# A float32 trunk of two layers: where and when the first two weight chunks after a norm are split

## The edit

The first two chunks after a norm get a place of their own (`ahead_place`): spent tiles of `uh` and `ul`, the rows of the feed-forward's input that the down projection has finished with, instead of the two slots of `wh` and `wl`. Their casts wait for an earlier chunk (`ahead_free`). The tables move the casts and subtractions: the first piece is now cast ahead of the squares of half 0, the second between them; the subtractions come after the first residual tile is taken and after the fold. In the latent phase, `first_pair` takes row k of both chunks before row k+1 (it took all rows of one chunk, then all of the other), and the scaled tiles lead by two and not four.

```diff
         def casts_among(ph):
-            return {4: {0: [(16, 0)], 2: [(16, 1)], DT: [(17, 0)], DT + 1: [(17, 1)]}, 2: {-1: [(9, 0), (9, 1)]},
-                    1: {2: [(5, 0)], 4: [(5, 1)]}}[len(ph["rows"])]
+            return {4: {"first": [(16, 0)], "between": [(16, 1)], -1: [(17, 0)], 3: [(17, 1)]}, 2: {-1: [(9, 0), (9, 1)]},
+                    1: {"first": [(5, 0)], "between": [(5, 1)]}}[len(ph["rows"])]
         def rests_among(ph):
-            return {4: {0: [(16, 0)], 2: [(16, 1)], DT: [(17, 0)], DT + 1: [(17, 1)]}, 2: {-1: [(9, 0)], DT: [(9, 1)]},
-                    1: {DT - 1: [(5, 0)], DT: [(5, 1)]}}[len(ph["rows"])]
+            return {4: {"taken": [(16, 0)], "folded": [(16, 1)], 0: [(17, 0)], DT: [(17, 1)]}, 2: {-1: [(9, 0)], 3: [(9, 1)]},
+                    1: {"taken": [(5, 0)], "folded": [(5, 1)]}}[len(ph["rows"])]
+        def ahead_place(ph, s):
+            hi, lo = ((ul, 4 * s), (ul, 8 + 4 * s)) if len(ph["rows"]) == 2 else ((uh, 4 * s), (ul, 4 * s))
+            return tuple(flat(t[:, a:a + 4, :]).rearrange("p (k c) -> p k c", c=CW) for t, a in (hi, lo))
+        def ahead_free(ph):
+            return 2 * ph["q"] + {4: chunks(ph) - 2, 2: 2, 1: 1}[len(ph["rows"])]
...
# ScalarE: split, half_squares, norm
-                act.wait_ge(chunk_done, 2 * pair + s - 1)
+                act.wait_ge(chunk_done, ahead_free(ahead) if ahead else 2 * pair + s - 1)
+                w_hi = ahead_place(ahead, s)[0] if ahead else wh[:, s]
...
-            def half_squares(ph, half):
+            def half_squares(ph, half, between=None):
                 before = ph["before"]
                 for t in range(2):
+                    if t and between:
+                        between()
                     act.wait_ge(evac[half], 2 * (before[("sa", "sb")[half]] + 2 - half) + t + 1)
...
+                    casts("first")
+                    if T == TOK:
+                        half_squares(ph, 0, lambda: casts("between"))
...
# VectorE: take_half, norm
+                    if t == 0 and taken:
+                        taken()
...
                     if T == TOK:
-                        take_half(ph, 0)
+                        take_half(ph, 0, lambda: rests("taken"))
                         fold_half(ph, 0)
+                        rests("folded")
...
-                    for k in range(4):
+                    lead = 4 if T == TOK else 2
+                    for k in range(lead):
                         scaled_tile(0, k)
...
# TensorE: first_pair, the latent branch
                 if norm["T"] == LAT:
-                    for s in range(2):
-                        for k in range(DT):
+                    for k in range(DT):
+                        pe.wait_ge((x_even, x_odd)[k % 2], norm["xp"] + k // 2 + 1)
+                        for s in range(2):
                             piece(2 * ph["q"] + s, k)
-                            pe.wait_ge((x_even, x_odd)[k % 2], norm["xp"] + k // 2 + 1)
```

More of the change, by code:

```diff
@@ L564, in split_chunk, with split @@
                 chunk = 2 * ph["q"] + m
-                split(chunk // 2, chunk % 2, rows=chunk_rows(ph, m), late=chunk >= 2 * late_pair, pieces=pieces)
-            def split(pair, s, rows=DT, late=False, pieces=(0, 1)):
-                act.wait_ge(chunk_done, 2 * pair + s - 1)
+                split(chunk // 2, chunk % 2, rows=chunk_rows(ph, m), late=chunk >= 2 * late_pair, pieces=pieces,
+                      ahead=ph if m >= chunks(ph) else None)
+            def split(pair, s, rows=DT, late=False, pieces=(0, 1), ahead=None):
+                act.wait_ge(chunk_done, ahead_free(ahead) if ahead else 2 * pair + s - 1)
+                w_hi = ahead_place(ahead, s)[0] if ahead else wh[:, s]
                 for p in pieces:
@@ L571, in split @@
                     act.wait_ge(raw_landed[slot], 16 * raw_count(late, pair, s))
-                    nc.scalar.copy(flat(wh[:, s, k0:k0 + part_rows]), raw[:, slot, 0:part_rows * CW]).then_inc(hi_ready, 1)
+                    nc.scalar.copy(flat(w_hi[:, k0:k0 + part_rows]), raw[:, slot, 0:part_rows * CW]).then_inc(hi_ready, 1)
             def tile_done(set_use, s, t, n):
@@ L675, in half_tile @@
                                              bias=modT[:, m0 + k, half:half + 1]).then_inc(x_hi_done, 1)
-                    if T == TOK:
-                        half_squares(ph, 0)
-                    act.wait_ge(unit_ready, units_of(ph["L"], 3 * ph["sub"] + 1))
                     def casts(k):
@@ L681, in casts @@
                             split_chunk(before, m, (p,))
+                    casts("first")
+                    if T == TOK:
+                        half_squares(ph, 0, lambda: casts("between"))
+                    act.wait_ge(unit_ready, units_of(ph["L"], 3 * ph["sub"] + 1))
                     casts(-1)
@@ L857, in rest_chunk, with rest @@
                 chunk = 2 * ph["q"] + m
-                rest(chunk, chunk % 2, rows=chunk_rows(ph, m), late=chunk >= 2 * late_pair, pieces=pieces)
-            def rest(chunk, s, rows=DT, late=False, pieces=(0, 1)):
+                rest(chunk, chunk % 2, rows=chunk_rows(ph, m), late=chunk >= 2 * late_pair, pieces=pieces,
+                     ahead=ph if m >= chunks(ph) else None)
+            def rest(chunk, s, rows=DT, late=False, pieces=(0, 1), ahead=None):
+                w_hi, w_lo = ahead_place(ahead, s) if ahead else (wh[:, s], wl[:, s])
                 for p in pieces:
@@ L863, in rest @@
                     dve.wait_ge(hi_ready, 2 * chunk + p + 1)
-                    nc.vector.tensor_tensor(flat(wl[:, s, cut]), raw[:, raw_slot(late, s, p), 0:part_rows * CW],
-                                            flat(wh[:, s, cut].bitcast(F32)), ALU.subtract).then_inc(lo_ready, 1)
+                    nc.vector.tensor_tensor(flat(w_lo[:, cut]), raw[:, raw_slot(late, s, p), 0:part_rows * CW],
+                                            flat(w_hi[:, cut].bitcast(F32)), ALU.subtract).then_inc(lo_ready, 1)
             def start_piece(p, s):
@@ L908, in fold, with take_half @@
                 nc.vector.tensor_tensor(ssq[:, cut], ssq[:, cut], tmp[:, t, cut], ALU.add).then_inc(sq_folded, 1)
-            def take_half(ph, half):
+            def take_half(ph, half, taken=None):
                 before, cut = ph["before"], slice(half * LAT, (half + 1) * LAT)
@@ L1113, in _ @@
                         x_lo(0, k)
[L1114 to L1117, removed]
+                        if k + lead < DT:
+                            scaled_tile(0, k + lead)
                     if T == TOK:
@@ L1617, in first_pair @@
                 norm = ph["before"]
+                ahead = [ahead_place(norm["before"], s) for s in range(2)]
                 if norm["T"] == LAT:
-                    for s in range(2):
-                        for k in range(DT):
+                    for k in range(DT):
+                        pe.wait_ge((x_even, x_odd)[k % 2], norm["xp"] + k // 2 + 1)
+                        for s in range(2):
                             piece(2 * ph["q"] + s, k)
-                            pe.wait_ge((x_even, x_odd)[k % 2], norm["xp"] + k // 2 + 1)
                             for t in range(2):
@@ L1626, in first_pair @@
                                 cut = slice(t * P, (t + 1) * P)
-                                ins = products_beside(pt[:, 2 * s + t, :], wh[:, s, k, cut], wl[:, s, k, cut], xh[:, k, :],
+                                ins = products_beside(pt[:, 2 * s + t, :], ahead[s][0][:, k, cut], ahead[s][1][:, k, cut], xh[:, k, :],
                                                       k == 0, k == DT - 1)
@@ L1641, in first_pair @@
                                     claim(s, (ph["sa"], ph["sb"])[s], t)
-                                for w in (wh, wl):
-                                    nc.tensor.matmul(pt[:, 2 * s + t, cut], w[:, s, k, t * P:(t + 1) * P], xh[:, k, cut],
-                                                     start=(k == 0 and w is wh), stop=False)
+                                for n, w in enumerate(ahead[s]):
+                                    nc.tensor.matmul(pt[:, 2 * s + t, cut], w[:, k, t * P:(t + 1) * P], xh[:, k, cut],
+                                                     start=(k == 0 and n == 0), stop=False)
                             pe.wait_ge((x_even, x_odd)[k % 2], norm["xp"] + half * DT // 2 + k // 2 + 1)
                             for t in range(2):
-                                ins = nc.tensor.matmul(pt[:, 2 * s + t, cut], wh[:, s, k, t * P:(t + 1) * P], xl[:, k, cut],
+                                ins = nc.tensor.matmul(pt[:, 2 * s + t, cut], ahead[s][0][:, k, t * P:(t + 1) * P], xl[:, k, cut],
                                                        start=False, stop=(k == DT - 1))
```

## The program it belongs to

```python
def _modulate(h, shift, scale):
    return _rms(h) * (1.0 + scale) + shift
def _swiglu(h, w13, w2):
    a, b = jnp.split(h @ w13, 2, axis=-1)
    return (jax.nn.silu(a) * b) @ w2
for i in range(DEPTH):
    ...
    h = h + 0.5 * ml[2] * _swiglu(_modulate(h, ml[0], ml[1]), ffn1_w13[i], ffn1_w2[i])
    hc = hc + 0.5 * mc[2] * _swiglu(_modulate(hc, mc[0], mc[1]), ffn1_w13[i], ffn1_w2[i])
    a_l = _modulate(h, ml[3], ml[4])
    a_c = _modulate(hc, mc[3], mc[4])
    ...
    h = h + ml[5] * o_l
    h = h + 0.5 * ml[8] * _swiglu(_modulate(h, ml[6], ml[7]), ffn2_w13[i], ffn2_w2[i])
    ...
return _rms(h) * final_norm_g
```

## The kernel as it stood

| what | value |
|---|---|
| median of the runs | 1877.64 us |
| the profiled execution, its span | 1875.5 us |
| TensorE busy (products) | 1841.4 us, 98% |
| VectorE busy | 1184.7 us, 63% |
| ScalarE busy | 690.9 us, 37% |
| waits of TensorE's line 1643 for VectorE's `wl`, in total | 1.4 us, 3 times |
| waits of TensorE's line 1647 for VectorE's `xl` | 0.8 us, 3 times |
| median time from issue to landing of a 512 KB load | 4.1 us (`ffn_w`), 4.3 us (`diff_w_in`) |
| granted clock at 1672 to 1678 us (latent norm), at 1678 to 1684 us | 0.50, 0.95 of full speed |

### Profiler output for the unedited kernel

One profiled execution on the slowest core, in us unless ns is written; L12 is line 12 of the kernel. 1 busy time (PEld: TensorE's weight loads), 2 busy tenths in 40 slices (PEclk: granted clock), 3 DMA queues, 4 the chain that ended last, 5 costly groups with the idle time before them and its releaser, 6 DMA issues.

```text
span 1875.5 us, 27443 instructions
## 1 busy us (share of the span) xinstructions
PE 1841.4 (98%) x9984; PEld 1579.8 (84%) x9984; DVE 1184.7 (63%) x1894; ACT 690.9 (37%) x1160; POOL 148.7 (8%) x228
## 2 busy tenths in 40 slices
PE   8999999999989999999999999999999999999997
PEld 7888888898966898888889888888898899978886
DVE  7877772355478478777424787763258655667764
ACT  5322322233358342232222332322235333545653
POOL 0001000100301201100000111000000000000000
PEclk9999999999999999999999999999999999999999
DMA  8566643335420146656333566642334222545553
GB/s 324 170 201 194 195 147 107 93 104 163 135 68 1 60 140 207 197 181 195 98 106 93 170 204 195 194 143 84 101 121 134 82 88 91 187 153 193 185 168 124
DMA packets 81311, 271.85 MB, mean 145 GB/s; under 512 B 9426, under 2 KB 13778, under 8 KB 81234
## 3 DMA queue, kind: packets, MB, share of 16 engines
q1 hardware_dynamic: 61778, 201.58, 33.1%
q0 software_dynamic: 19456, 69.22, 12.3%
HBM read 267.62 MB, written 1.05 MB: 143 GB/s over the span
## 4 chain that ended last, share of the span: by engine, by line
PE 91%; DVE 4%; issue 2%; ACT 2%; DMA 0%; POOL 0%; SPq 0%; DVEq 0%; POOLq 0%; ACTq 0%
PE pt L1444 20%; PE pt L1447 20%; PE pt L1445 20%; PE pt L1419 9%; PE pt L1418 4%; PE pt L1643 2%; PE pt L1859 2%; PE pt L1861 2%; PE pt L1860 2%; DVE wl L864 1%; PE pt L1647 1%; PE pt L1521 1%; PE pt L1488 1%; PE pt L1743 1%; PE pt L1744 1%
## 5 line engine op out<-in xcount | busy, mean ns | idle before, releaser
L864 DVE TENSOR_TENSOR wl<-raw,wh 128x1024 fp32r<-128x1024 f32 (+2 forms) x394 | 432.3, 1136 | 409.9 <-ACT wh L572 405.0
L1444 PE MATMUL pt<-xh,wh 128*128 128x512 f32 (+1 forms) x1312 | 495.1, 377 | 0.1
L1445 PE MATMUL pt<-xh,wl 128*128 128x512 f32 (+1 forms) x1312 | 494.1, 377 | 0.0
L1447 PE MATMUL pt<-xl,wh 128*128 128x512 f32 (+1 forms) x1312 | 492.7, 376 | 0.0
L572 ACT CAST wh<-raw 128x1024 fp32r<-128x1024 f32 (+2 forms) x394 | 364.1, 970 | 271.1 <-PE pt L1447 154.7
L875 DVE CUSTOM_DVE_ANT_0 pt<-modw,raw 128x1024 f32<-128x1024 f32 x256 | 305.7, 1254 | 11.3 <-DMA modw<-in_mod_rows 11.1
L1447 PEld LDWEIGHTS pt<-xl,wh 128*128 128x128 f32 x1312 | 247.5, 189 | 45.3
L1444 PEld LDWEIGHTS pt<-xh,wh 128*128 128x128 f32 x1312 | 247.6, 189 | 44.8 <-issue 0.3
L1445 PEld LDWEIGHTS pt<-xh,wl 128*128 128x128 f32 x1312 | 247.6, 189 | 44.6
L721 ACT CAST uh<-tmp 128x512 f32 (+3 forms) x88 | 49.8, 568 | 289.4 <-DVE tmp L1169 280.9
L1444 PE MATMUL pt<-uh,wh 128*128 128x512 f32 x396 | 154.0, 389 | 0.0
(11 more groups left out here) (223 smaller groups left out, 2762.3 us busy)
## 6 DMA issues: line engine op xcount, KB each, us to landing
raw<-in_ffn_w SPq DMA_DIRECT2D x238, 512.0 KB, 4.1
modw<-in_mod_rows POOLq DMA_DIRECT2D x128, 512.0 KB, 4.6
raw<-in_ret_w_in SPq DMA_DIRECT2D x48, 512.0 KB, 4.5
raw<-in_diff_w_in SPq DMA_DIRECT2D x24, 512.0 KB, 4.3
raw<-in_ffn_w SPq DMA_DIRECT2D x32, 256.0 KB, 3.9
raw<-in_ret_w_out SPq DMA_DIRECT2D x16, 512.0 KB, 4.1
region<-in_mod_rows SPq DMA_DIRECT2D x8, 512.0 KB, 14.4
region<-in_mod_start SPq DMA_DIRECT2D x8, 512.0 KB, 14.8
```

The source lines that it names most:

```text
L864: nc.vector.tensor_tensor(flat(wl[:, s, cut]), raw[:, raw_slot(late, s, p), 0:part_rows * CW], flat(wh[:, s, cut].bitcast(F32)), ALU.subtr ...
L1444: nc.tensor.matmul(bank, w_hi[:, k, cut], hi(k), start=a, stop=False)
L1445: nc.tensor.matmul(bank, w_lo[:, k, cut], hi(k), start=False, stop=False)
L1447: return nc.tensor.matmul(bank, w_hi[:, k, cut], lo(k), start=False, stop=b)
```

## On the chip

The edit cost 0.54% of the run time.

| | before | changed |
|---|---|---|
| median of the runs | 1877.0 us (5 runs, 1876.0 to 1878.1) | 1886.97 us (5 runs, 1885.9 to 1889.4) |
| ratio | | 1.0054, 95% interval 1.0043 to 1.0065 |
| span of the profiled execution | 1875.5 us | 1884.3 us |

The change costs 0.54%, about 10 us. The page of the changed kernel shows hardly anything of it: TensorE is busy 1841.3 us, before it was 1841.4.

A forecast was written before the change was run, and what follows sets the result against it. TensorE, busy 98% of the span with an in-order queue, sets the time. Norms -3, attention norm +4, latent phase +2.4 and half clock +2 sum to +5.4 us: predicted 1883 us, range 1877.5 to 1888.5.

The forecast's parts named there:

- both causes: Norm after the attention: 4 us lost; latent first pair: 2.9 us stall minus 0.5 us from the shorter lead.
- 3 us to be won at the norms behind a feed-forward: Three norms after a down projection: 1.5 us lost at the second chunk returns, net gain about 1 us each.
- 2 us for the half clock: Attention norm and latent phase: a stall may halve the clock; 2 us allowed for both stalls.
- the last of the projection: Norm after the attention: next chunk's loads go out only at 652.90, after the projection's last chunk was subtracted.
- 4.7 us of stall: Norm after the attention: TensorE stalls about 4.7 us, minus 0.7 us won later, 4 us lost.
- a load that lands 4.1 us after its issue: Norm after the attention: the next chunk's loads go out at 652.90 and land near 657.
- a stall of 2.9 us: Latent phase row by row: about 1.1 us of products cover 4 us of work, so TensorE stalls 2.9 us.
- The 0.5 us forecast from the shorter lead: Latent phase: the shorter lead takes 0.5 us off the 2.9 us stall.
- the delay before the sums was put at 0.5 us: Norms after a feed-forward: chunk 16's cast and subtraction come earlier, pushing last square and sums by about 0.5 us.

## Afterwards

### Why the prediction was right, and where its terms were off

The forecast was 1883 us, slower, from 1877.5 to 1888.5; it came to 1886.97. The direction and both causes were right, and two terms were mis-sized, both to the same side: 3 us to be won at the norms behind a feed-forward, where 0.1 us came, and 2 us for the half clock, where 4.6 came at the two stalls and 1.5 at a third place.

**The main cause, the norm after the attention.** The change puts the cast of the next chunk's first piece ahead of the squares on ScalarE, and its subtraction ahead of the second residual tile on VectorE. Both engines work in order, and the piece's load is issued only when the same piece of the chunk before has been subtracted, since both use the same part of `raw`. (The forecast called that chunk the last of the projection; the trace has it going to the new places, from 650.02 us on, so it is the next phase's first. The time of the load is the same.) The load went out at 651.69 us, the cast started at 655.62 after 4.68 us of idle time, and TensorE, whose next work in order is to sum the squares, waited 4.35 us. The forecast had 4.7 us of stall and a load that lands 4.1 us after its issue; the cast began after 3.9. With the old order put back at this norm alone the kernel took 1879.6 us, 2.1 over the kernel before instead of 10: this order is three quarters of what the change costs. The Trainium skill, "TensorE: Matmul & The Clock Gate", section "Architectural detail: the array is 16× 32×32, not 1× 128×128", says that the queues of ScalarE and VectorE are strict first in, first out; the trace agrees, with a square that had its operand at 653.1 us and began at 656.57, behind the cast.

**The second cause, the latent first pair row by row.** The forecast said that with both chunks ending together only 1.1 us of products would cover the 4 us of copy, SiLU, cast and subtraction, a stall of 2.9 us. TensorE waited 2.95 us. With the loop chunk by chunk again the kernel took 1882.6 us; with row by row kept, but the next weights cast and subtracted before the banks are copied, it took 1881.8 us and TensorE didn't wait there. So the covering was lost, not the row order bad in itself. The 0.5 us forecast from the shorter lead (two scaled tiles ahead and not four) came too: from the spread to the latent phase's first product passed 2.85 us instead of 3.41, and 2.76 in the run with the lead of two and the loop chunk by chunk, so it is the lead's and not the loop's.

**A term too small: the half clock behind the stalls.** The forecast allowed 2 us for both. The trace shows 2.9 us behind the first (granted clock 0.53 from 659 to 665 us) and 1.7 us behind the second (0.62 from 1696 to 1700 us), 4.6 us in all, and a third stretch that the forecast hadn't, 1.5 us at the norm after the second feed-forward. Against that stand two stretches at half clock of the kernel before, at the attention's start and in the retention, which the changed kernel doesn't have; it gains 0.9 and 1.4 us on it there. No run separates these from the rest. The forecast did not count on their going: had they stayed, the changed kernel would by an estimate from these two shifts have taken 2.3 us more, some 1889.3 us, 0.8 outside the range. That it stayed inside owes something to luck.

**The term that failed: "Net gain about 1 us each, 3 us in all"** at the norms behind a feed-forward. The win at the second chunk came: from the sums to the second chunk the first of these norms makes up 1.5 us. But the delay before the sums was put at 0.5 us, and TensorE waited 1.0, 2.1 and 0.9 us there. Two of the norms still gained 0.9 us each. The one with 2.1 us lost 1.7: a stretch at half clock behind its stall (mean clock 0.50 from 1028 to 1031 us) cost 1.5 us, as much as the second chunk won. The timeline of the changed kernel at the norm with 2.1 us:

```profile
1021.91 1.05 ACT L583 CAST uh<-raw 128x1024 fp32r<-128x1024 f32 x1 [5.37 <-DMA raw<-in_ffn_w]
...
1024.63 1.04 ACT L583 CAST uh<-raw 128x1024 fp32r<-128x1024 f32 x1 [1.36 <-DMA raw<-in_ffn_w]
1025.58 0.41 ACT L590 ACTIVATE tmp<-hT 128x256 f32<-128x256 f32 x1
...
1026.60 0.58 PE L1690 MATMUL pt<-ones,tmp 128*128 128x1 f32 x4 [2.09 <-DVE tmp L924]
```

The forecast followed the first piece alone. The second piece's cast stands between the two squares and waits for a load of its own, 1.36 us here, and the second square waits behind it. At the other two norms that load had landed in time; there the second square waited 0.43 and 0.36 us for the residual tile, which VectorE took behind the subtraction. With this order alone, both faults taken out, the kernel took 1876.1 us, and with it taken out as well 1876.5, each about 1 us under its own runs of the kernel before: what the second chunk wins, the sums and a stretch at half clock give back. The remaining 1 us is inside the noise of both comparisons (intervals 0.9987 to 1.0005 and 0.9983 to 1.0002).

**The places themselves** cost nothing: with them alone the ratio was 0.9992 (0.9983 to 1.0002). The gains that the change could have had were small from the start, 1.4 and 0.8 us of waits in the trace before.

### What to carry to other kernels

Work that waits for a DMA doesn't belong ahead of a critical chain on an engine that runs in order, even if the result is wanted early: ask when the load can be issued (what frees its buffer), add its landing, and do so for each piece that stands between two links of the chain. When an order is changed so that two streams end together, look for what used to run under the later one. And where TensorE is busy 98% of the time, look for what follows a stall: those of 4.35 and 2.95 us cost about 1.6 times their length here.

### What the runs showed of the hardware

- The stalls of 4.35 and 2.95 us were followed by further losses of 2.9 and 1.7 us at half clock, although TensorE had work without a break from then on. One of 2.0 us, at 1018 to 1024 us in the run with the three norms' order alone, had such a stretch behind it too (mean clock 0.72), and so had one of 1.5 us at the same norm in the run with the latent loop put back (0.50 from 1029 to 1032 us), while those of 1.0 and 0.9 us in the changed kernel had none (1.00 from 392 to 396 and from 1393 to 1397 us).
- Stretches at half clock can come and go where the instructions are the same: those of the attention's start and of the retention are in the trace of the kernel before (clock 0.66 from 541 to 546 and from 1575 to 1580 us) and not in the changed one (1.00). Of the five other runs they are in those with the places alone and with the new order at the three norms alone. Why is open.
